# First adaLN rows of a diffusion layer in 128-column pieces on four column groups of TensorE, and the opening stage in order of token groups

### Which function is being tuned?

```python
ada = jax.nn.silu(cond) @ p['w_ada'] + p['b_ada']
sh1, sc1, g1, sh2, sc2, g2 = jnp.split(ada, 6, axis=-1)
h = modulate(layer_norm(x), sh1, sc1)     # x * (1 + scale) + shift
proj = h @ p['w_in']
...
```

### What does the change do?

All eight loads of `w_ada` are now multiplied on TensorE. Each 512-column block is taken in four pieces of 128 columns, and piece q writes its two rows to partitions 32q and 32q+1, that is, to another group of 32 columns of the array. One transpose then turns a block's 128 partitions to columns, where four did before. VectorE's sums and TensorE's folds are gone. The loads, the transposes and the first two output tiles go in nine pieces by token group and channel blocks (`FIRST_PIECES`: first kk, last kk, group); modulation moves from ScalarE to VectorE, so for each piece VectorE modulates, ScalarE rounds and VectorE subtracts. Statistics of tiles 5 to 8 come between the first pieces.

```diff
...
-ROW_BLOCKS = (2, 0, 3, 1)
-ACC_LOADS = (2, 5)
+QUADS = 4
+FIRST_PIECES = ((0, 2, 0), (2, 4, 0), (0, 4, 1), (0, 2, 2), (2, 4, 2), (4, 6, 0), (6, 8, 0), (4, 8, 1), (4, 8, 2))
+N_PIECE1 = 5
+X_PAIR = (0, 1, 2, 1, 2, 1, 2, 2, 2)
+X_BEFORE = {3: 1, 4: 2, 5: 3, 6: 4, 7: 6, 8: 7}
...
-            for t in range(NT):
+            for t in range(3):
                 load_x0(t)
-                if t in (1, 3, 5, 8):
-                    load_ada1((1, 3, 5, 8).index(t))
+            load_ada1(0)
+            load_ada1(1)
+            load_x0(3)
+            load_ada1(2)
+            load_x0(4)
+            load_ada1(3)
             load_proj(0)
             load_proj(1)
+            for t in range(5, NT):
+                load_x0(t)
...
-            def ada1_rows(i, start):
+            def ada1_rows(i):
                 pe.wait_ge(ada1_in[i % ADA1_RING], 16 * (i // ADA1_RING + 1))
-                if start and i:
-                    pe.wait_ge(arow_ready, i // 2)
+                j, half = i // 2, i % 2
+                if j and not half:
+                    pe.wait_ge(arow_ready, j)
                 for k in range(KH):
-                    kk = (i % 2) * KH + k
-                    last = mm(ps[0:2, 6, :], colv[:, V_C + kk:V_CC + kk + 1:V_CC - V_C], adaw1[:, i % ADA1_RING, k, :],
-                              start=(start and k == 0), stop=(not start and k == KH - 1))
+                    kk = half * KH + k
+                    for q in range(QUADS):
+                        last = mm(ps[32 * q:32 * q + 2, 6, j * P:(j + 1) * P], colv[:, V_C + kk:V_CC + kk + 1:V_CC - V_C],
+                                  adaw1[:, i % ADA1_RING, k, q * P:(q + 1) * P], start=(kk == 0), stop=(kk == KT - 1))
                 last.then_inc(pe_ada, 1)
-            def ada1_fold(a):
-                pe.wait_ge(acc1_ready, a + 1)
-                for w in both:
-                    last = mm(ps[0:2, 6, :], pick[:, w, :], (aacc0, aacc)[a][:, w, :], start=False, stop=(w == 1))
-                last.then_inc(pe_ada, 1)
             def ada1_cols(j):
                 pe.wait_ge(arow_ready, j + 1)
-                if j == 2:
-                    pe.wait_ge(ada_a, 1)
-                for b in range(AB):
-                    blk = ROW_BLOCKS[j] * AB + b
-                    last = nc.tensor.transpose(ps[:, 7, 2 * blk:2 * blk + 2], arow[:, j % 2, b * P:(b + 1) * P],
-                                               ident[0:2, 0:2])
-                return last
+                return nc.tensor.transpose(ps[:, 7, j * P:(j + 1) * P], arow[:, j, :], ident[:, :])
...
+            def first_piece(i):
+                k0, k1, g = FIRST_PIECES[i]
+                pe.wait_ge(h1lo_ready, i + 1)
+                for kk in range(k0, k1):
+                    k = kk % KH
+                    for tile in both:
+                        n = 2 * (kk // KH) + tile
+                        w_hi, w_lo = first_split(n)
+                        if k == 0 and g == 0:
+                            wait_lo(pe, n)
+                        for a, b in ((w_hi, h1hi), (w_hi, h1lo), (w_lo, h1hi)):
+                            last = mm(ps[:, 2 * g + tile, 0:GN], a[:, k * P:(k + 1) * P], b[:, kk, grp(g)],
+                                      start=(kk == 0 and a is w_hi and b is h1hi), stop=(kk == KT - 1 and a is w_lo))
+                        if k == KH - 1 and g == NG - 1:
+                            last.then_inc(pe_unit, 1)
...
             x_transposes(0)
             pe.wait_ge(cols_ready, 1)
-            ada1_rows(0, True)
-            for t in (1, 2, 3):
-                x_transposes(t)
-            ada1_rows(1, False)
+            pe.wait_ge(ones_ready, 3)
+            ada1_rows(0)
+            x_transposes(1)
+            x_transposes(2)
+            ada1_rows(1)
+            x_transposes(3)
+            ada1_cols(0)
+            ada1_rows(2)
             x_transposes(4)
+            ada1_rows(3)
+            ada1_cols(1).then_inc(pe_adaT, 1)
+            first_piece(0)
             x_transposes(5)
-            ada1_rows(3, True)
-            ada1_cols(0)
+            first_piece(1)
             x_transposes(6)
             x_transposes(7)
-            ada1_fold(0)
+            first_piece(2)
             x_transposes(8)
-            ada1_cols(1).then_inc(pe_adaT, 1)
-            ada1_rows(4, True)
...
-            pe.wait_ge(xT_out, NT)
-            first_tiles(0, 0)
-            ada1_fold(1)
-            first_tiles(0, 1)
-            ada1_rows(6, True)
-            ada1_rows(7, False)
-            first_tiles(0, 2, (0,))
+            ada1_rows(4)
+            ada1_rows(5)
+            ada1_rows(6)
+            first_piece(3)
             ada1_cols(2)
+            ada1_rows(7)
+            first_piece(4)
             ada1_cols(3).then_inc(pe_adaT, 1)
-            first_tiles(0, 2, (1,))
-            first_tiles(0, 3)
+            first_piece(N_PIECE1)
             pe.wait_ge(rowsd_in, 32)
             pe.wait_ge(ada_a, 2)
             for j in range(2):
-                last = nc.tensor.transpose(ps[:, 7, P * (j + 1):P * (j + 1) + n_half], rowsd[0:n_half, j, :],
+                last = nc.tensor.transpose(ps[:, 7, P * j:P * j + n_half], rowsd[0:n_half, j, :],
                                            ident[0:n_half, 0:n_half])
             last.then_inc(pe_rows, 1)
-            for k in range(KH):
-                first_tiles(1, k)
+            for i in range(N_PIECE1 + 1, len(FIRST_PIECES)):
+                first_piece(i)
...
+            def h1_hi(i):
+                k0, k1, g = FIRST_PIECES[i]
+                act.wait_ge(mod_ready, i + 1)
+                fn(h1hi[:, k0:k1, grp(g)], xT[:, k0:k1, grp(g)], ACT.Copy).then_inc(h1hi_ready, 1)
...
+            x_norm(1)
+            xT_evac(0)
+            x_norm(2)
+            xT_evac(1)
+            xT_evac(2)
+            arow_evac(0)
+            x_norm(3)
+            xT_evac(3)
+            x_norm(4)
+            xT_evac(4)
+            arow_evac(1)
             hi(0)
             hi(1)
-            arow_evac(1)
-            xT_evac(NT - 1)
-            h1_first()
-            h1_parts(1)
+            h1_hi(0)
+            x_norm(5)
+            h1_hi(1)
+            xT_evac(5)
+            x_norm(6)
+            xT_evac(6)
+            x_norm(7)
+            h1_hi(2)
+            xT_evac(7)
+            x_norm(8)
+            xT_evac(8)
             arow_evac(2)
-            for k in range(2, KH):
-                h1_parts(k)
+            h1_hi(3)
+            h1_hi(4)
+            arow_evac(3)
             first_hi(2)
             first_hi(3)
-            arow_evac(3)
-            for k in range(KH, KT):
-                h1_parts(k)
             act.wait_ge(wg_in, 16)
             fn(wg2[:, :, 0:NGATE], wgr[:, :, :], ACT.Copy).then_inc(wghi_ready, 1)
+            for i in range(N_PIECE1, len(FIRST_PIECES)):
+                h1_hi(i)
...
+            v.memset(ps[:, 6, :], 0.0).then_inc(ones_ready, 1)
...
+            def modulate(i):
+                k0, k1, g = FIRST_PIECES[i]
+                dve.wait_ge(xT_out, GT * (g + 1))
+                spans = ((0, grp(g)),) if g < NG - 1 else ((0, slice(g * GN, LAT)), (1, slice(LAT, T)))
+                for k in range(k0, k1):
+                    for w, tok_ in spans:
+                        last = tsc(xT[:, k, tok_], xT[:, k, tok_], ada1p[:, 0, k, w:w + 1], adaT[:, A_SH1 + k, w:w + 1],
+                                   ALU.mult, ALU.add)
+                last.then_inc(mod_ready, 1)
+            def h1_lo(i):
+                k0, k1, g = FIRST_PIECES[i]
+                dve.wait_ge(h1hi_ready, i + 1)
+                tt(h1lo[:, k0:k1, grp(g)], xT[:, k0:k1, grp(g)], h1hi[:, k0:k1, grp(g)].bitcast(F32), ALU.subtract
+                   ).then_inc(h1lo_ready, 1)
+            dve.wait_ge(ones_ready, 3)
+            x_stats(0)
+            x_stats(1)
+            neg_mean(0)
+            x_stats(2)
+            neg_mean(1)
+            neg_mean(2)
+            x_stats(3)
+            neg_mean(3)
+            x_stats(4)
+            neg_mean(4)
             dve.wait_ge(cols_ready, 1)
-            for i in range(KH):
-                ada1_acc(0, i)
-            ada1_acc(1, 0)
-            ada1_acc(1, 1)
+            ada1_evac(0)
+            modulate(0)
             lo(0)
             lo(1)
-            ada1_evac(0)
-            h1_lo_first(0)
-            ada1_acc(1, 2)
-            h1_lo_first(1)
-            ada1_acc(1, 3)
-            h1_lo_first(2)
-            for k in range(1, KH):
-                h1_lo(k)
+            x_stats(5)
+            h1_lo(0)
+            neg_mean(5)
+            modulate(1)
+            x_stats(6)
+            h1_lo(1)
+            neg_mean(6)
+            x_stats(7)
+            modulate(2)
+            neg_mean(7)
+            x_stats(8)
+            h1_lo(2)
+            neg_mean(8)
+            modulate(3)
+            h1_lo(3)
+            modulate(4)
+            h1_lo(4)
+            ada1_evac(1)
             first_lo(2)
```

(130 more changed lines are left out.)

### What did one profiled run look like?

One profiled execution on the slowest core, in us unless ns is written; L12 is line 12 of the kernel. 1 busy time (PEld: TensorE's weight loads), 2 busy tenths in 40 slices (PEclk: granted clock), 3 DMA queues, 4 the chain that ended last, 5 costly groups with the idle time before them and its releaser, 6 DMA issues.

```text
span 1290.8 us, 21593 instructions
## 1 busy us (share of the span) xinstructions
PE 1250.2 (97%) x7631; PEld 1140.6 (88%) x7631; DVE 1013.2 (78%) x1556; ACT 581.6 (45%) x1015; POOL 649.4 (50%) x519
## 2 busy tenths in 40 slices
PE   6999999999999999998999999999999999999996
PEld 2488899999998778998999999999999988888885
DVE  6466687965677788799878787878866599889898
ACT  5643113445466544554444444444434456345430
POOL 1001999504343011369798888879887764200011
PEclk9999999999999999999999999999999999999999
DMA  9534232553336531213636344454534669946882
GB/s 356 170 90 131 70 114 74 166 169 83 96 100 225 185 108 72 83 33 111 186 115 203 126 167 140 170 170 140 167 135 150 223 223 383 332 131 204 302 316 99
DMA packets 161779, 210.27 MB, mean 163 GB/s; under 512 B 10568, under 2 KB 98724, under 8 KB 161444
## 3 DMA queue, kind: packets, MB, share of 16 engines
q1 hardware_dynamic: 161214, 204.47, 48.3%
q0 software_dynamic: 288, 4.72, 0.9%
q10 hardware_dynamic: 197, 0.06, 0.0%
HBM read 161.49 MB, written 47.72 MB: 162 GB/s over the span
## 4 chain that ended last, share of the span: by engine, by line
PE 52%; POOL 2%; DVE 1%; issue 1%; ACT 0%; POOLq 0%
PE ps L1664 11%; PE ps L1662 11%; PE ps L1663 11%; PE ps L1695 6%; PE ps L1697 6%; PE ps L1696 6%; POOL tlo L2331 0%; POOL ulo L2331 0%; POOL xlo L2331 0%; POOL dwlo L2331 0%; POOL xwlo L2331 0%; PE ps L1185 0%; POOL wsum L2536 0%; DVE z L3372 0%; DVE z L3371 0%
## 5 line engine op out<-in xcount | busy, mean ns | idle before, releaser
L3186 DVE SCALAR_TENSOR_TENSOR ps<-gs,taps,ps 128x945 f32<-128x945 f32 (+2 forms) x176 | 215.7, 1226 | 10.0 <-ACT ps L2109 4.6
L2478 POOL TENSOR_TENSOR rstd<-mv,neghalf 128x1 f32<-128x1 f32 x27 | 24.7, 916 | 258.2 <-DVE mv L3363 156.9
L1278 PE MATMUL ps<-h1hi,whi 128*128 128x384 f32 x336 | 118.5, 353 | 0.9 <-DVE wlo L2675 0.9
L1695 PE MATMUL ps<-dwhi,uhi 128*128 128x512 f32 x290 | 113.1, 390 | 1.3 <-POOL dwlo L2331 1.3
L1697 PE MATMUL ps<-dwhi,ulo 128*128 128x512 f32 x290 | 112.8, 389 | 0.0
L1696 PE MATMUL ps<-dwlo,uhi 128*128 128x512 f32 x290 | 112.8, 389 | 0.0
L1278 PE MATMUL ps<-h1hi,wlo 128*128 128x384 f32 x336 | 112.5, 335 | 0.0
L1278 PE MATMUL ps<-h1lo,whi 128*128 128x384 f32 x336 | 112.4, 335 | 0.0
L2331 POOL TENSOR_TENSOR wlo<-raw,whi 128x512 fp32r<-128x512 f32 x40 | 56.7, 1419 | 81.6 <-ACT whi L1767 48.9
L1662 PE MATMUL ps<-thi,xhi 128*128 128x288 f32 x320 | 94.3, 295 | 2.0 <-issue 1.1
L1664 PE MATMUL ps<-thi,wlo 128*128 128x288 f32 x320 | 94.4, 295 | 0.0
(11 more groups left out here) (456 smaller groups left out, 4010.8 us busy)
## 6 DMA issues: line engine op xcount, KB each, us to landing
raw<-in_w_up SPq DMA_DIRECT2D x78, 256.0 KB, 4.6
u_rows<-val SPq DMA_DIRECT2D x22, 576.0 KB, 2.9
adaw<-in_w_ada SPq DMA_DIRECT2D x24, 512.0 KB, 3.9
st<-in_w_down SPq DMA_DIRECT2D x22, 512.0 KB, 4.3
t_rows<-st SPq DMA_DIRECT2D x11, 1024.0 KB, 4.6
raw<-in_w_in SPq DMA_DIRECT2D x40, 256.0 KB, 4.2
w_raw<-in_w_down SPq DMA_DIRECT2D x33, 256.0 KB, 5.5
v_raw<-u_rows SPq DMA_DIRECT2D x33, 256.0 KB, 5.0
```

Of the source, the lines that this page charges most:

```text
L1278: last = mm(ps[:, bank, 0:GN], a[:, n % 2, k * P:(k + 1) * P], b[:, kk, grp(g)], start=(kk == 0 and a is whi and b is h1hi), stop=(kk == K ...
L1695: mm(out, u_hi, w_hi, start=start, stop=False, skip_group_check=True)
L2478: tt(rstd[:, j % 4, :], mv[:, j % 4, 1:2], neghalf[:, 0, :], ALU.pow).then_inc(rstd_ready, 1)
L3186: step(stt(a3[:, ro, co], g3[:, ri, ci], taps[:, tap:tap + 1], a3[:, ro, co], ALU.mult, ALU.add), 2 + m)
```

### What were the times without the change?

| | before |
|---|---|
| time, median of 3 runs | 1292.21 us (1292.18 to 1294.74) |
| span of the profiled execution | 1290.8 us |
| TensorE matmul busy | 1250.2 us (97%) |
| VectorE busy | 1013.2 us (78%) |
| ScalarE busy | 581.6 us (45%) |
| GpSimd busy | 649.4 us (50%) |

### Did it help?

Run time stayed within half a per cent, up by 0.45%.

The changed kernel takes 1299.21 us (median of 4 runs, 1297.56 to 1300.46) against 1292.20 us before. The ratio is 1.0045, with a 95% interval of 1.0034 to 1.0057: slower by about half a per cent. The profiled execution has a span of 1295.7 us against 1290.8, so its trace holds 4.9 us of the loss. It is the fastest of the four; the other three, with spans of 1297.3 to 1298.6 us, left no trace.

What follows compares the result with a forecast made beforehand. TensorE was taken to bound the kernel nearly everywhere, but the VectorE, ScalarE, VectorE hand-over to end the first tiles: about 21 us after a read-out at 60 to 61 us, break-even 57.5, so 3 us lost: 1295 us, between 1283 and 1303.

Steps and rivals of the forecast that it cites:

- a shift of the end of the first tiles passes to the end of the kernel: Opening stage: with TensorE 97% busy, a changed end time of the first two tiles reaches the kernel's end almost whole.
- a load of rows would fall from 3.5 to about 1.9 us: Row products on TensorE: 3.5 us per load falls to about 0.9 with full column-group overlap, stays without; taken as 1.9.
- the end would be set by the hand-over VectorE, ScalarE, VectorE in the second half: Second-half pieces of the first tiles: four without overlap on VectorE, 15 us; about 21 us from read-out through last matmuls.
- this second read-out would come at 60 to 61 us: Second half of shift and scale: read out at 60 to 61 us, behind four statistics and late rows; break-even 57.5 us.
- the kernel would lose 3 us: Whole kernel: second read-out at 60 to 61 us against break-even at 57.5 us, so 3 us lost; chance of slower 0.41.
- The other side: Opening stage: full column-group overlap, row products off the path, read-out near 52 us, 6 us gained, 1286 us; faster 0.34.

### Why was the prediction right in direction and small in size?

The main cause of the measured outcome is the new order of the opening stage, not the column groups. With the column groups alone (all loads of rows on TensorE, VectorE's sums gone), in the old order, the kernel took 1284.93 us, a ratio of 0.9940 to before; with the new order as well it took 1299.21 us, a ratio of 1.0045. The last matmul of the first two tiles starts at 78.49 us before, at 69.05 with the column groups alone and at 83.24 in the whole change.

- That a shift of the end of the first tiles passes to the end of the kernel: right. The tiles end 4.75 us later and the span is 4.9 us longer. In one edited kernel it did not hold: with VectorE modulating one piece ahead, 2.40 us at the tiles were 1.0 us at the end, since the clock fell once more at about 443 us.
- That a load of rows would fall from 3.5 to about 1.9 us: too cautious. Two loads took 1.93 us together, so about 1 us each, and the four groups overlap nearly fully.
- That the end would be set by the hand-over VectorE, ScalarE, VectorE in the second half, about 21 us from the read-out of the second half of shift and scale to the last matmul: right. It took 21.7 us, and with VectorE modulating one piece ahead it took 19.9 us.
- That this second read-out would come at 60 to 61 us, since four statistics stand between the first pieces and the rows of the second half stand behind the last tile's transposes: near by its time, 61.51 us, and right in the second part of its mechanism. With the last tile and rows ahead of the third piece the read-out came at 56.93 us, and the kernel took 1293.59 us. The part of the statistics was not tried. That the time came out so near is in part luck: 3.25 us of it are a cost that the prediction did not have (the next point), and against that it priced the four loads of rows ahead of the read-out at 1.9 us each, 7.6 us, where they took 4.05 us, 3.55 us less.
- That the kernel would lose 3 us: the loss was 7.0 us between the medians, 4.9 us between the traces. The term that was left out of the sum is the granted clock ahead of the read-out. The new order leaves TensorE without work for up to 5.2 us at a time; the pieces after the longer waits begin with matmuls every 0.32 us in place of 0.17, at 1.2 in place of 2.4 GHz. With matmuls of no use in the waits the clock stayed at 1.00, the read-out came at 58.26 us, the tiles ended 3.24 us earlier and the kernel took 1295.41 us. In the trace the read-out is 0.5 to 1.5 us later than forecast and the hand-over 0.7 us longer, which makes 4.75 in place of 3 us. The 2.1 us between the loss of the medians and that of the traces are not explained: the three slower runs left no trace, and their mean granted clock, 0.989 to 0.990, was not below the 0.988 of the traced one.
- The other side, that with full overlap the row products would leave the path and the kernel would gain 6 us: its condition came true and the gain did not, because of the new order's losses; one of them is that the rows of the second half wait for their turn behind the last token tile. In the old order the same overlap did gain: 1284.93 us against 1292.77 us of the kernel before on the same chip.

What was shown by runs: the gain of the column groups, and three losses of the order, which add up. Moving the last tile and rows ahead of the third piece made the tiles end 4.33 us earlier, filling the waits 3.24 us, modulating one piece ahead 2.40 us, and all three together 9.68 us. What stays open: the last 4.5 us between the changed kernel without these three losses and the column groups in the old order. The statistics between the first pieces and the modulation on VectorE are candidates that were not tried; a wait of 1.61 us for VectorE that is left in the second half speaks for the latter.

### What carries over to other kernels?

A change with two parts should be run as two: here one part alone gave a ratio of 0.9940 and both together 1.0045. When work on the busiest engine gets cheaper, look at what it waits for next; beginning earlier in small pieces helps only if no piece waits in order behind work that comes late, and a wait of TensorE can cost twice, once as idle time and once for the matmuls that follow at the lower clock. The second price counts only where those matmuls are on the path: here 3.2 us ahead of the second read-out of shift and scale, and nothing behind it, as long as VectorE set the end there. Where one engine has both the first and the last step of a chain over pieces, let it do the first step of the next piece ahead of the last step of this one.

### What did the hardware show that was not expected?

Two loads of rows are 32 products with two weight columns and 128 moving columns on four column groups; they leave 64 records in 1.93 us, 0.030 us each on the mean. The same two loads in the 512-column form of the kernel before are 8 products, which leave 16 records in 7.03 us, 0.44 us each.

The granted clock can also fall after work has begun again. In the kernel with the last tile and rows moved, TensorE waited 2.22 us and resumed at 61.65 us with matmuls 0.17 us apart; from about 63 us they were 0.32 us apart, so that two of them took 0.84 in place of 0.51 us:

```profile
62.63 0.51 PE L1205 MATMUL ps<-h1hi,wearly 128*128 128x384 f32 x2
...
63.23 0.84 PE L1205 MATMUL ps<-h1hi,wearly 128*128 128x384 f32 x2
```

And a change early in a kernel can bring such a fall far behind it: with VectorE modulating one piece ahead in the opening stage, the granted clock was 0.83 from 440 to 450 us, where the changed kernel had 1.00, and of 2.40 us gained 1.0 was left.
